# Convolution group norm of a hybrid decoder step: mean squares on four column groups of TensorE, inverse roots spread on four row groups

**Trace summary.** One profiled execution on the slowest core, in us unless ns is written; L12 is line 12 of the kernel. 1 busy time (PEld: TensorE's weight loads), 2 busy tenths in 40 slices (PEclk: granted clock), 3 DMA queues, 4 the chain that ended last, 5 costly groups with the idle time before them and its releaser, 6 DMA issues.

```text
span 671.3 us, 9632 instructions
## 1 busy us (share of the span) xinstructions
PE 641.9 (96%) x3809; PEld 544.5 (81%) x3809; DVE 513.9 (77%) x599; ACT 351.5 (52%) x353; POOL 147.1 (22%) x81
## 2 busy tenths in 40 slices
PE   8999999988999999999979999999999999999894
PEld 6999899988997897578857888888888888888641
DVE  4326446699767376877679999999999999999887
ACT  4538423322226162012506877877777777777732
POOL 0000514422221330400020211122212222200657
PEclk9999999999999999999779999999999999999998
DMA  9972112111612205089249999999999999998443
GB/s 289 380 291 64 63 63 64 63 63 63 188 63 63 85 17 201 0 276 410 75 148 351 355 411 408 414 418 395 413 412 406 409 419 406 401 413 326 137 164 133
DMA packets 48994, 163.16 MB, mean 243 GB/s; under 512 B 4342, under 2 KB 23626, under 8 KB 36668
## 3 DMA queue, kind: packets, MB, share of 16 engines
q1 hardware_dynamic: 42092, 137.22, 54.0%
q0 software_dynamic: 6864, 25.43, 10.0%
HBM read 142.67 MB, written 19.96 MB: 242 GB/s over the span
## 4 chain that ended last, share of the span: by engine, by line
PE 86%; DVE 8%; ACT 2%; POOL 1%; issue 1%; DMA 1%; SPq 0%; DVEq 0%
PE bank L1922 25%; PE bank L1934 13%; PE bank L1651 7%; PE bank L1652 7%; PE bank L1804 5%; PE bank L1644 5%; PE bank L1686 4%; PE bank L1912 2%; PE bank L2026 1%; PE bank L1884 1%; PE bank L1839 1%; PE bank L1944 1%; PE bank L1814 1%; PE bank L2038 1%; PE bank L1615 1%; PE bank L1616 1%
## 5 line engine op out<-in xcount | busy, mean ns | idle before, releaser
L1439 DVE TENSOR_TENSOR RA<-FA,RA 128x2048 fp32r<-128x2048 f32 x93 | 212.7, 2289 | 20.8 <-ACT RA L929 20.2
L929 ACT ACTIVATE RA<-FA 128x2048 fp32r<-128x2048 f32 x93 | 179.0, 1925 | 41.5 <-PE bank L1922 25.5
L1922 PE MATMUL bank<-RA 128*128 128x512 f32 x768 | 184.9, 395 | 2.9 <-DVE RA L1444 2.0
L1922 PEld LDWEIGHTS bank<-RA 128*128 128x128 f32 x768 | 141.0, 188 | 34.0 <-DVE RA L1444 2.4
L1651 PE MATMUL bank<-RA 128*128 128x272 f32 x432 | 109.1, 290 | 0.0
L1652 PE MATMUL bank<-RA 128*128 128x272 f32 x432 | 108.5, 288 | 0.0
L1934 PE MATMUL bank<-RA 128*128 128x512 f32 x384 | 89.9, 390 | 1.4 <-DVE RA L1449 1.4
L1934 PEld LDWEIGHTS bank<-RA 128*128 128x128 f32 x384 | 72.0, 188 | 16.6 <-DVE RA L1449 1.6
L1651 PEld LDWEIGHTS bank<-RA 128*128 128x128 f32 x432 | 81.5, 189 | 0.0
L1652 PEld LDWEIGHTS bank<-RA 128*128 128x128 f32 x432 | 81.4, 188 | 0.0
L1073 DVE TENSOR_TENSOR RA<-FA,RA 128x2048 fp32r<-128x2048 f32 (+1 forms) x18 | 48.6, 2699 | 26.6 <-ACT RA L776 26.2
(11 more groups left out here) (271 smaller groups left out, 800.8 us busy)
## 6 DMA issues: line engine op xcount, KB each, us to landing
FA<-w_up SPq DMA_DIRECT2D x32, 1024.0 KB, 7.4
FA<-w_gate SPq DMA_DIRECT2D x32, 1024.0 KB, 7.0
FA<-w_down SPq DMA_DIRECT2D x32, 1024.0 KB, 7.9
FA<-w_in SPq DMA_DIRECT2D x13, 1024.0 KB, 5.1
y_by_slot<-FA POOLq DMA_DIRECT2D x14, 512.0 KB, 7.6
y_by_slot<-FA POOLq DMA_DIRECT2D x1, 5120.0 KB, 21.6
FA<-w_out SPq DMA_DIRECT2D x4, 1024.0 KB, 5.1
FA<-x_prompt SPq DMA_DIRECT2D x8, 256.0 KB, 5.1
```

The lines of the kernel that those rows point to most:

```text
L929: nc.scalar.activation(split[split_slot(bi, j)][0], raw[place], ACT.Copy).then_inc(m_hi, 1)
L1439: tt_(sl[1], raw[place], f(sl[0]), ALU.subtract).then_inc(m_lo, 1)
L1922: last = mm(out[:, :], xgT[par][x_][:, kt, :], w[w_][:, t, :], start=(kt == 0 and i == 0), stop=(kt == KT - 1 and i == 2))
```

**Timings so far.**

- median of 3 runs: 677.18 us (675.67 to 677.3)
- profiled execution, time: 673.15 us
- profiled execution, span: 671.3 us
- TensorE matmul busy: 641.9 us (96%)
- VectorE busy: 513.9 us (77%)
- ScalarE busy: 351.5 us (52%)
- GpSimd busy: 147.1 us (22%)
- chain that ended last: PE 86%, DVE 8%, ACT 2%, POOL 1%
- granted TensorE clock, mean: 0.985
- 340 to 610 us: PE busy, DMA share: 267.13 of 270 us, 0.98

**Reference program.**

```python
def group_rms(x, g, n_groups):
    shp = x.shape
    xf = x.astype(jnp.float32).reshape(shp[:-1] + (n_groups, shp[-1] // n_groups))
    xf = xf * lax.rsqrt(jnp.mean(xf * xf, axis=-1, keepdims=True) + RMS_EPS)
    return (xf.reshape(shp) * g.astype(jnp.float32)).astype(x.dtype)

# in token_mixer
    proj = x @ w_in                       # (tokens, 3584): q, fz, i, g, gb, gc, cx
    ...
    o = group_rms(o.reshape(B, T, HGRN_WIDTH).astype(x.dtype), hgrn_norm_g, HGRN_HEADS)
    o = o * jax.nn.silu(g)
    u = gc * cx
    up = jnp.concatenate([conv_buf.astype(u.dtype), u], axis=1)
    y = sum(conv_w[j] * up[:, j:j + T] for j in range(CONV_K))
    yc = group_rms(gb * y, conv_norm_g, CONV_GROUPS)
    ...
    out = jnp.concatenate([o, yc.astype(o.dtype)], axis=-1) @ w_out
```

**Modification.** The selector of groups becomes one matrix of 128 by 32, `two_groups`, whose columns 0 and 1 pick the two groups of a tile. The mean squares of tile j go to partitions 32j to 32j+31 of the bank, so the four matmuls of a half no longer accumulate into one region; the roots and reciprocals then work on 128 partitions in place of 8. The spreading matrix is made by four matmuls into the same four stretches of partitions in place of four transposes. `spread` is called twice in place of eight times, after the tiles 1 and 3 of the last chunk, each time with four matmuls that take rows 32j to 32j+31 and write to banks 4 to 7. The half of the tokens is now the outer order, so VectorE's multiplications and the waits of ScalarE and of the first state updates are renumbered.

```diff
--- before.py
+++ after.py
@@ -96,8 +96,7 @@
     c = np.zeros((P, C_N), np.float32)
     c[:, C_ID:C_ID + P] = np.eye(P)
     c[:, C_TRI:C_TRI + P] = p[:, None] < p[None, :]
-    for j in range(4):
-        c[:, C_SEL + 8 * j:C_SEL + 8 * j + 8] = 2 * j + p[:, None] // 64 == np.arange(8)[None, :]
+    c[:, C_SEL:C_SEL + 32] = p[:, None] // 64 == np.arange(32)[None, :]
     c[:, C_ONE:C_ONE + P] = 1.0
     t = np.arange(T)
     c[:, C_RST:C_RST + T] = np.where(t < SEQ, t % P != 0, (t - SEQ) % DS != 0)
@@ -148,9 +147,9 @@
         const = fa(0, C_N)
         ident, tri = const[:, C_ID:C_ID + P], const[:, C_TRI:C_TRI + P]
         ones = const[:, C_ONE:C_ONE + P]
-        groups = const[:, C_SEL:C_SEL + 32].rearrange("p (j g) -> p j g", j=4)
+        two_groups = const[:, C_SEL:C_SEL + 32]
         reset = const[:, C_RST:C_RST + T]
-        groups_t = const[0:8, C_RST:C_RST + 4 * P].rearrange("p (j c) -> p j c", j=4)
+        groups_t = const[:, C_RST:C_RST + P]
         small = const[:, C_SM:C_SM + 96]
         o_small = C_N
         params = fa(o_small, 88)
@@ -194,7 +193,7 @@
         o_sq = [fa(B0, 512), fa(B0 + 512, 512)]
         o_n = [fa(B0 + 1024, 512), fa(B0 + 1536, 512)]
         q_msk = fa(U0, H * DB * NS).rearrange("p (h b t) -> p h b t", h=H, b=DB)
-        r_conv = fa(B0 + 1024, T)[0:8, :]
+        r_conv = fa(B0 + 1024, T)
         xr = fa(E0, NTT * D).rearrange("p (t n) -> p t n", t=NTT)
         ln = fa(Q0, 4 * D).rearrange("p (i n) -> p i n", i=4)
         x1T = [fa(U0, 2 * D).rearrange("p (k t) -> p k t", k=KT),
@@ -827,7 +826,7 @@
                 if o == 9:
                     act.wait_ge(s_selt, 1)
                     act.wait_ge(s_b, H)
-                    nc.scalar.activation(const[0:8, C_RST:C_RST + 4 * P], bank[7][0:8, :], ACT.Copy).then_inc(s_sel, 1)
+                    nc.scalar.activation(groups_t, bank[7][:, 0:P], ACT.Copy).then_inc(s_sel, 1)
                 if o == NCH - 1:
                     act.wait_ge(s_p, H * LEVELS)
                     nc.scalar.activation(ex[1][:, :, :], b[:, :, :], ACT.Exp).then_inc(s_e, 1)
@@ -840,12 +839,12 @@
                 if o == NCH:
                     for g in range(2):
                         act.wait_ge(s_cms, g + 1)
-                        nc.scalar.activation(r_conv[:, g * HT:(g + 1) * HT], bank[6 + g][0:8, 0:HT], ACT.Sqrt,
-                                             bias=eps_rms[0:8, :], scale=1.0 / 64).then_inc(s_crt, 1)
+                        nc.scalar.activation(r_conv[:, g * HT:(g + 1) * HT], bank[6 + g][:, 0:HT], ACT.Sqrt,
+                                             bias=eps_rms, scale=1.0 / 64).then_inc(s_crt, 1)
             evacuate(NCH - 1)
 
             for j in range(4):
-                act.wait_ge(s_cf, 2 * j + 2)
+                act.wait_ge(s_cf, 4 + j + 1)
                 nc.scalar.activation(xT[0][:, 4 + j, :], yc[:, j, :], ACT.Copy).then_inc(s_ch, 1)
             nc.scalar.activation(x_tail[:, 4:8, 0:NS], yc[:, :, SEQ:T], ACT.Copy).then_inc(s_ch, 1)
             hi(NCH + 1)
@@ -1188,9 +1187,9 @@
             dve.wait_ge(s_crt, 2)
             nc.vector.reciprocal(r_conv, r_conv).then_inc(s_crc, 1)
             for m in range(8):
-                j, cols = m // 2, slice((m % 2) * HT, (m % 2 + 1) * HT)
+                j, cols = m % 4, slice((m // 4) * HT, (m // 4 + 1) * HT)
                 dve.wait_ge(s_cbc, m + 1)
-                stt(yc[:, j, cols], yc[:, j, cols], params[:, 16 + j:17 + j], bank[6 + m % 2][:, 0:HT], ALU.mult,
+                stt(yc[:, j, cols], yc[:, j, cols], params[:, 16 + j:17 + j], bank[4 + j][:, 0:HT], ALU.mult,
                     ALU.mult).then_inc(s_cf, 1)
             evacuate(NCH - 1)
 
@@ -1651,18 +1650,20 @@
                                 mm(pb[:, 0:HT], lhs, xT[x_][:, kt, 0:HT], start=first, stop=end)
                                 last = mm(ps[:, 0:HT], lhs, xT[x_][:, kt, HT:T], start=first, stop=end)
                     last.then_inc(s_tile, 1)
-                    if o == NCH - 1 and j:
-                        spread(2 * j - 2)
-                        spread(2 * j - 1)
-
-            def spread(m):
-
-                if m == 0:
+                    if o == NCH - 1 and j in (1, 3):
+                        spread(j // 2)
+
+            def spread(half):
+
+                if half == 0:
                     pe.wait_ge(s_crc, 1)
-                if m >= 2:
-                    pe.wait_ge(s_cf, m - 1)
-                mm(bank[6 + m % 2][:, 0:HT], groups_t[:, m // 2, :], r_conv[:, (m % 2) * HT:(m % 2 + 1) * HT],
-                   start=True, stop=True).then_inc(s_cbc, 1)
+                    pe.wait_ge(s_ktc, H + 1)
+                for j in range(4):
+                    if half:
+                        pe.wait_ge(s_cf, j + 1)
+                    rows = slice(32 * j, 32 * j + 32)
+                    mm(bank[4 + j][:, 0:HT], groups_t[rows, :], r_conv[rows, half * HT:(half + 1) * HT],
+                       start=True, stop=True).then_inc(s_cbc, 1)
 
             def pairs(li):
 
@@ -1698,7 +1699,7 @@
                 if o_ == 7:
                     pe.wait_ge(s_ps, SLEVELS + 1)
                     for j in range(4):
-                        last = tr(bank[7][0:8, j * P:(j + 1) * P], groups[:, j, :], ident)
+                        last = mm(bank[7][32 * j:32 * j + 32, 0:P], two_groups, ident, start=True, stop=True)
                     last.then_inc(s_selt, 1)
                 if o_ == 11:
                     pe.wait_ge(s_cb, 4)
@@ -1725,8 +1726,8 @@
                     pe.wait_ge(s_pc, NP_LEVELS)
                     for g in range(2):
                         for j in range(4):
-                            last = mm(bank[6 + g][0:8, 0:HT], groups[:, j, :], sq[:, j, g * HT:(g + 1) * HT],
-                                      start=(j == 0), stop=(j == 3))
+                            last = mm(bank[6 + g][32 * j:32 * j + 32, 0:HT], two_groups, sq[:, j, g * HT:(g + 1) * HT],
+                                      start=True, stop=True)
                         last.then_inc(s_cms, 1)
 
             pe.wait_ge(s_eva, len(act_tiles))
@@ -1734,7 +1735,9 @@
             pe.wait_ge(s_qx, 1)
 
             def update(c):
-                if c >= 2:
+                if c < 2:
+                    pe.wait_ge(s_cf, 5 + c)
+                else:
                     pe.wait_ge(s_st, c - 1)
                 for h in range(H):
                     last = mm(bank[4 + c % 2][:, h * P:(h + 1) * P], k_tok[:, h, c, :], v_tok[:, c, h * P:(h + 1) * P],
```

**After the run.** Run time went down by 1.0%.

Measured: 669.65 us with the change against 677.05 us before, ratio 0.990 (95% interval 0.9879 to 0.9928). That is 7.4 us less by the medians, 4.9 to 8.2 us by the interval: faster by about 1%, clear of the noise, and outside the predicted range of 673.2 to 678.2 us on the fast side.

What follows compares the result with a forecast made beforehand. TensorE was taken to bound the kernel around the change. The terms -3.4 + 0.5 + 1.2 - 0.2 = -1.9 us gave a forecast of 675.3 us, range 673.2 to 678.2.

Steps and rivals of the forecast that it cites:

- the last chunk can't start earlier, since its low weights are ready only at 218.2 us: Before the last chunk: the sums shrink from 3.76 us to about 1, but this gain of 2.8 us becomes a wait.
- GpSimd's masking adds 1.2 us to line 1073: On VectorE's line 1073: 2.8 us of masking, released earlier, falls onto it and starts the last chunk 1.2 us later.
- Row groups run side by side: Spreads in the last chunk: two runs cost about 0.5 us each, 1.0 in place of 4.44, saving 3.4.
- The last evacuation of ScalarE: Before the state updates: the evacuation that the last pair of spreads hid comes back as a wait of about 0.5 us.
- Making the spreading matrix: Where the spreading matrix is made, the change saves 0.2 us.
- The shift did reach the end: After the change: TensorE stays the bound up to the experts, so the whole shift, -1.9 us, should reach the end.

**Why the prediction was wrong.**

The prediction was 675.3 us, 1.9 us less than before. "The stage" below goes from the first of the four small transposes after chunk 12 of the input projection to the first state update of the recurrence. The traces showed it at 22.80 us before and 17.23 us after.

**Main cause.** The change made the kernel faster (669.65 against 677.05 us) because TensorE was the bound of this stage in both of its places, and both sets of small matmuls now run side by side in the array. The sums of squares fell from 3.76 to 1.05 us on four column groups, the spreads from 4.44 to 1.34 us on four row groups; the stage fell by 5.57 us. Each part was seen by itself: with the new sums and the old spreads the stage lost 2.70 us, with the new spreads and sums taken one after the other 3.10. For the sums, no run parts the column groups from the end of the accumulation into one region, which came with them; but eight records on one row group, not accumulated, took 0.25 us each, against 0.24 us for a record of the accumulated sums, so the accumulation is an unlikely cause.

**The step that failed: "the last chunk can't start earlier, since its low weights are ready only at 218.2 us".** The prediction wrote off the 2.7 us of the sums as a new wait. It took its evidence from an inferred releaser: TensorE's weight load before the last chunk carried the mark "<-DVE RA L1073", and that VectorE instruction, which makes the low part of a chunk of weights, ended at 218.23, just ahead. But line 1073 runs 18 times, once for each chunk of the input and the output projection. The loop of the source splits the weights of chunk o ahead of the copies of the transposed keys, and the split that ended at 218.23 comes behind those copies: it belongs to the next chunk, the first of the output projection. The last chunk waits for 14 increments of the semaphore `s_lo`, and the 14th execution of line 1073 is the one before it, which ran from 198.08 to 203.09 us. With the new sums and the old spreads, the last chunk's matmuls ran from 216.91 us while the supposed releaser only started at 217.01. In the changed kernel the gap before those weight loads is still 0.44 us (0.46 before), another sign that it was no wait for VectorE. Two events in a row were taken for cause and effect; counting the semaphore's increments would have told them apart.

**A second term failed: "GpSimd's masking adds 1.2 us to line 1073".** The overlap came as forecast: GpSimd's masking of the queries moved from 218.78 to 216.98 us, that is from 4.52 to 1.85 us behind the start of the stage. But VectorE's instruction took 2.27 us as before, and GpSimd's paid instead: its first masking instruction took 2.73 us where it had taken 0.73. And the term could not have counted even with another size, since the last chunk does not wait for that instruction. Without these two errors the prediction's own terms give -3.4 - 2.7 + 0.5 - 0.2 = -5.8 us in place of -1.9; the stage lost 5.57.

**What held.** Row groups run side by side: the estimate for the two runs was 1.0 us, the measure 1.34; 3.10 us were saved where 3.4 had been summed. With all four matmuls of a run on one row group, the run took 2.03 us in place of 0.67 and the stage 20.02 in place of 17.23. The Trainium skill, page "TensorE: Matmul & The Clock Gate", section "Measured speedup vs the span model", gives 3.07 times for four row tiles of 32 rows at 512 columns; 2.03 / 0.67 = 3.03 at 272 columns agrees with it. The last evacuation of ScalarE, which the final pair of spreads had hidden, came back as a wait of 0.42 us, forecast 0.5. Making the spreading matrix, forecast as 0.2 us less, took TensorE 0.36 us in place of 0.44; a difference of 0.08 is lost in the scatter, since from the first projection to the stage 201.09 us passed before and 201.19 and 202.73 in two executions after. The shift did reach the end: from the last of the router's logits to the end of the program 345.7 and 345.4 us passed before, 345.9 and 345.0 after.

**What is left between 5.57 and 7.4 us.** Nothing that these runs can tell from scatter. Two profiles of the unchanged kernel differ by 2.8 us in span at the same 22.8 us stage, 2.35 of it between the first state update and the end of the router's logits, where the granted clock falls to 0.50 at different moments (0.89 against 0.66 in the same 5 us). Span less stage is 648.5 and 651.3 us before, 650.9 and 651.2 after. The interval of the ratio, 4.9 to 8.2 us, holds 5.57. On another set of executions the difference of the medians was 6.6 us, and held against 31 executions of the unchanged kernel at equal mean granted clock the changed one lies 5.8 us below (5.0 to 6.6, an estimate). That the shorter stage moves the clock's low stretch in its favour was not shown.

**What to carry to other kernels.**

When TensorE bounds a stage, small matmuls that use a fraction of the rows or columns take as long one after the other as if they used them all (0.23 to 0.28 us a record here): four of them on four row groups or four column groups took a third of the time or less here. The other engines are not untouched: ScalarE's roots and VectorE's reciprocals took as long on 128 partitions as on 8 (0.49 us for one root and 3.53 us for the reciprocals, before 0.48 and 3.54), but GpSimd's masking, released earlier, fell onto a VectorE instruction and took 4.82 us in place of 2.81. It was off the critical path. Before a saving is written off as hidden behind a wait, settle which execution of the named line the wait counts, by the semaphore's increments in the source, and do not trust that the instruction that ended last is the releaser. Where the expected gain is about one per cent or less, judge by the stage in the traces, which repeated to 0.03 us, and by the timed median only with its interval; here the mean granted clock of each execution took up part of the scatter, 4.6 us for 0.01.

**What the runs showed of the hardware.**

In two overlaps of VectorE and GpSimd here, the engine that started second ended as if it had waited until the first was done. The timeline of GpSimd in the changed kernel, 217 to 217.9 us, the first of its four masking instructions, and the same instruction in the kernel before, 218 to 219 us, where VectorE was idle when it started:

```profile
216.98 2.73 POOL L642 TENSOR_TENSOR FA<-FA 128x256 f32<-128x256 f32 x1 [12.75 <-PE bank L1729]
```

```profile
218.78 0.73 POOL L643 TENSOR_TENSOR FA<-FA 128x256 f32<-128x256 f32 x1 [15.43 <-PE bank L1728]
```

VectorE's line 1072 had started at 216.84, 0.14 us earlier, and ran its usual 2.27 us to 219.11; GpSimd's instruction, 0.73 us by itself, ended only at 219.71, that is 0.60 us behind it. In the kernel before, the order was the other way round for an earlier pair. GpSimd's timeline, 200 to 200.2 us and then 201 to 201.1 us:

```profile
197.34 3.60 POOL L636 TENSOR_TENSOR FA<-FA 128x2048 f32<-128x2048 f32 x1 [25.36 <-PE bank L1686]
```

```profile
200.90 2.45 POOL L636 TENSOR_TENSOR FA<-FA 128x128 f32<-128x128 f32 x1
```

VectorE's line 1073 started at 198.08, while the first of these ran, and took 5.01 us: it ended at 203.09, 2.15 us after GpSimd's first instruction had ended at 200.94. GpSimd's second one, over 128 columns only, ended at 203.35, just behind VectorE. The Trainium skill, page "SBUF — State Buffer", section "SBUF: two separate sides", says that a VectorE instruction with two inputs in SBUF and a GpSimd instruction that reads SBUF take a shared pair of ports under an exclusive lock, and that whichever starts first has it for the whole instruction; both cases agree with it. So it is the order of the two starts, 0.14 us apart here, that decided which engine paid.

Four column groups gave 3.76 / 1.05 = 3.6 times, on sums over 128 rows, against sums accumulated on one; four row groups gave 3.0 times, each to a bank of its own. The number of rows and columns that a matmul used when it took its turn alone hardly showed in its time: a pair of spreads took 1.11 us on 8 rows and on 32, and a record of the sums 0.24 us with 8 columns of weights and 0.23 with 128.
